# GpSimd's weight splits and rotations in finer pieces: columns of 128 to 256 instead of 256 to 1024

### What is the reference?

```python
def hybrid_layer(x, w_in, w_out, ...):            # first block, two layers
    h = rms_norm(x, g_pre)
    q_h, f_h, i_h, z_h, q_a, k_a, v_a, z_a = split(h @ w_in)
    o_h = rms_norm(hgrn2(q_h, f_h, i_h, lb)) * silu(z_h)      # gated recurrence, 8 heads of 128
    q_a, k_a = rotary(q_a), rotary(k_a)
    o_a = sliding_window_attention(q_a, k_a, v_a, sinks) * silu(z_a)   # 16 heads of 64, window 128
    return x + rms_norm(concat(o_h, o_a) @ w_out)

# second block, two layers, 16 meta tokens ahead of the 1024
    f_in, q, k, v, gate = split(rms_norm(h_res) @ w_in)
    f_out = fourier_mixer(f_in, w_f)              # 4 groups of 128
    q, k = rotary(rms_norm(q)), rotary(rms_norm(k))   # the first 16 of each 64 values are rotated
    o = rms_norm(diff_attention(q, k, v, lam))    # 4 heads, two softmaxes each, all 1040 tokens
    h_res = h_res + (concat(f_out, o) * silu(gate)) @ w_out
```

### Which lines change?

Every split outside the local attention and outside the first block's output weights gets `parts=8`: on 1024 columns that is four casts of 256 and eight subtractions of 128. Before, it was one cast and one subtraction of 1024 in the heads, at the start of the local attention and in the Fourier groups, and two casts of 512 and four subtractions of 256 in the second block's attention and output weights. The rotations of the second block go from four pieces of 260 columns to eight of 130. The first two splits of each layer and all waits and orders stay as they are.

```diff
-    split_in(L * WP_A + h * 2 + j // 2, j % 2, i0 + (h * 4 + j - 2) * 2 + 2)          # head_tile
+    split_in(L * WP_A + h * 2 + j // 2, j % 2, i0 + (h * 4 + j - 2) * 2 + 2, 8)
...
-    split_in(L * WP_A + e0 // 2, 1, i0 + I_HEAD)
+    split_in(L * WP_A + e0 // 2, 1, i0 + I_HEAD, 8)
...
-    split_in(L * WP_A + 1, 0, i0 + 3)
+    split_in(L * WP_A + 1, 0, i0 + 3, 8)
...
-    split_in(L * WP_A + e0 // 2 + 1, 0, i0 + I_HEAD + 2)
+    split_in(L * WP_A + e0 // 2 + 1, 0, i0 + I_HEAD + 2, 8)
...
-    split_in(L * WP_A + e0 // 2 + 1, 1, i0 + I_HEAD + 4)
+    split_in(L * WP_A + e0 // 2 + 1, 1, i0 + I_HEAD + 4, 8)
...
     for gr in range(1, GROUPS):
-        split_in(wp + gr, 0, i0 + 6 * gr - (3 if gr > 1 else 2))
-        split_in(wp + gr, 1, i0 + 6 * gr)
+        split_in(wp + gr, 0, i0 + 6 * gr - (3 if gr > 1 else 2), 8)
+        split_in(wp + gr, 1, i0 + 6 * gr, 8)
...
-    split_in(wp + GROUPS + n // 2, n % 2, used, 4)                                    # split_tile
+    split_in(wp + GROUPS + n // 2, n % 2, used, 8)
...
-    parts = [slice(a, a + T2 // 4) for a in range(0, T2, T2 // 4)]                    # roped2
+    parts = [slice(a, a + T2 // 8) for a in range(0, T2, T2 // 8)]
...
     for n in range(CT2):                                                              # second block's output weights
         if n % 4 < 2:
-            split(wp + GROUPS + 2 * HEADS2 + n // 4, n % 4, WH2[:, n, :], WL2[:, n, :], raw[:, n % 4, :], 4)
+            split(wp + GROUPS + 2 * HEADS2 + n // 4, n % 4, WH2[:, n, :], WL2[:, n, :], raw[:, n % 4, :], 8)
         else:
-            split(L * 2 + n // 4, n % 4, WH2[:, n, :], WL2[:, n, :], raw2[:, n % 4 - 2, 0:D], 4)
+            split(L * 2 + n // 4, n % 4, WH2[:, n, :], WL2[:, n, :], raw2[:, n % 4 - 2, 0:D], 8)
```

### Where does the old version spend its time?

One profiled execution on the slowest core, in us unless ns is written; L12 is line 12 of the kernel. 1 busy time (PEld: TensorE's weight loads), 2 busy tenths in 40 slices (PEclk: granted clock), 3 DMA queues, 4 the chain that ended last, 5 costly groups with the idle time before them and its releaser, 6 DMA issues.

```text
span 3393.2 us, 58287 instructions
## 1 busy us (share of the span) xinstructions
PE 3275.6 (97%) x17920; PEld 2698.5 (80%) x17920; DVE 2024.4 (60%) x5310; ACT 1569.0 (46%) x3221; POOL 1583.5 (47%) x2536
## 2 busy tenths in 40 slices
PE   8999999999999999999999999999998999899988
PEld 6888887666888888887666889978885799788866
DVE  5767775666356767775666354267765333766653
ACT  5545453444255545443444253255654222555643
POOL 6655665545624665655545621233335222333351
PEclk9999999999999999999999999999998999999999
DMA  5111112111221111112111221211112412111124
GB/s 158 38 33 37 31 37 60 47 38 44 98 97 46 38 32 37 35 34 64 44 40 42 100 100 56 71 48 35 46 42 85 153 63 71 43 40 42 46 87 145
DMA packets 217817, 204.15 MB, mean 60 GB/s; under 512 B 17900, under 2 KB 185212, under 8 KB 216968
## 3 DMA queue, kind: packets, MB, share of 16 engines
q1 hardware_dynamic: 197536, 137.80, 14.3%
q0 software_dynamic: 12208, 47.03, 3.9%
q10 hardware_dynamic: 7800, 15.99, 1.4%
HBM read 145.84 MB, written 37.01 MB: 54 GB/s over the span
## 4 chain that ended last, share of the span: by engine, by line
PE 78%; DVE 8%; issue 4%; ACT 3%; POOL 3%; DMA 3%; SPq 1%; DVEq 0%; ACTq 0%; POOLq 0%
PE banks L1080 30%; PE banks L1401 7%; PE banks L1337 5%; PE banks L1228 5%; PE banks L1309 4%; PE banks L1488 3%; PE banks L1423 3%; PE banks L1194 2%; PE banks L1118 2%; PE banks L1216 2%; PE banks L1204 2%; PE banks L1479 1%; POOL H L712 1%; PE banks L1465 1%; PE banks L1362 1%
## 5 line engine op out<-in xcount | busy, mean ns | idle before, releaser
L1080 PE MATMUL banks<-H,whi 128*128 128x512 f32 x3200 | 1037.8, 405 | 4.7 <-ACT VT L1625 3.8
L1080 PEld LDWEIGHTS banks<-H,whi 128*128 128x128 f32 x3200 | 573.2, 188 | 174.5 <-issue 65.2
L1080 PE MATMUL banks<-H,wlo 128*128 128x512 f32 x1600 | 627.2, 392 | 0.0
L709 POOL CAST whi<-raw 128x256 fp32r<-128x256 f32 (+2 forms) x266 | 182.1, 710 | 794.6 <-PE banks L1080 306.6
L712 POOL TENSOR_TENSOR wlo<-raw,whi 128x128 fp32r<-128x128 f32 (+2 forms) x442 | 432.1, 1005 | 12.2
L1401 PE MATMUL banks<-H,whi 128*128 128x346 f32 (+1 forms) x1536 | 376.0, 327 | 2.6 <-ACT VK L1849 1.7
L1080 PEld LDWEIGHTS banks<-H,wlo 128*128 128x128 f32 x1600 | 301.0, 188 | 66.6
L2539 DVE TENSOR_SCALAR_CACHE_REDUCE SP<-banks 128x346 f32<-128x346 f32 (+3 forms) x432 | 201.1, 513 | 241.5 <-PE banks L1466 240.8
L1401 PEld LDWEIGHTS banks<-H,whi 128*128 128x128 f32 x1536 | 267.8, 190 | 9.8 <-issue 5.6
L1785 ACT ACTIVATE SM<-SM,stt 128x256 f32<-128x256 f32 (+1 forms) x256 | 124.9, 489 | 291.1 <-DVE stt L2379 291.1
L2242 DVE TENSOR_TENSOR EX<-EX,QB 128x128 f32<-128x128 f32 (+1 forms) x448 | 252.8, 588 | 2.4 <-issue 0.5
(11 more groups left out here) (317 smaller groups left out, 7341.2 us busy)
## 6 DMA issues: line engine op xcount, KB each, us to landing
raw<-in_w_in SPq DMA_DIRECT2D x148, 512.0 KB, 3.7
raw<-in_w_out SPq DMA_DIRECT2D x64, 256.0 KB, 2.6
XT<-x_resident POOLq DMA_DIRECT2D x18, 512.0 KB, 4.0
x_resident<-XT POOLq DMA_DIRECT2D x18, 512.0 KB, 2.9
raw<-in_w_out SPq DMA_DIRECT2D x18, 512.0 KB, 4.9
RQ<-QR SPq DMA_DIRECT2D x112, 64.0 KB, 2.0
XB<-x_resident POOLq DMA_DIRECT2D x14, 512.0 KB, 4.7
SR<-cat_resident SPq DMA_DIRECT2D x16, 448.0 KB, 3.6
```

The costliest lines, as they stand in the source:

```text
L709: last = nc.gpsimd.tensor_copy(hi[:, a:a + n * min(parts, 2)], src[:, a:a + n * min(parts, 2)])
L1080: last = nc.tensor.matmul(bank(half if bk is None else bk), w[:, slot, k, :], H[:, part, a:a + 512], start=k == 0 and n == 0, stop=k == DT ...
```

### How fast was the old version?

| | us |
|---|---|
| median of three runs | 3394.48 (3386.1 to 3394.51) |
| the profiled execution, its own time | 3395.0 |
| its span, first to last instruction | 3393.2 |
| TensorE busy | 3275.6 |
| VectorE busy | 2024.4 |
| GpSimd busy | 1583.5 |
| ScalarE busy | 1569.0 |

### What was expected?

GpSimd was taken to bound only the second block's output-weight stretches, TensorE nearly everything else. The terms, 13.4 - 1.0 + 1.0 = 13.4 us on 3395.0, gave 3408.4, forecast as 3408; range for 8 in 10: 3396 to 3417.

### What happened to the run time?

Change in run time: +0.39%.

The changed kernel takes 3407.11 us (median of six runs, 3404.55 to 3411.32); the kernel before, run beside it, 3393.63. The ratio is 1.0039, with a 95% interval of 1.0029 to 1.0049: slower by 13.5 us. The prediction was 3408. The profiled execution took 3407.76 us, its span 3405.9.

What follows compares the result with a forecast made beforehand.

Steps and rivals of the forecast that it cites:

- What bounds the kernel: TensorE is busy nearly throughout; GpSimd bounds only the second block's output-weight splits, 41.6 and 40.5 us in the two layers.
- Term (output tiles): Second block's eight output-weight splits per layer, four to eight parts: 0.84 us each, 6.7 us a layer, 13.4 slower in all.
- The rival that GpSimd gets its losses back: Output-weight stretches: shorter pieces collide less with VectorE; 3391 us if all the loss went, 3400 if half; chance 0.2.
- The rival that a cut is nearly free: Where VectorE hinders GpSimd, a piece's fixed part hides; three quarters of the 13.4 us hidden, 3398 us; chance 0.1.
- the estimate from the Trainium skill: Dispatch at 50 cycles and 1.2 GHz: six more instructions cost 0.25 us, the sixteen splits 4.0 us, time about 3398.
- The rival that VectorE's gains reach TensorE in more places: Beyond the first heads, VectorE's shorter instructions give back 3 us a layer elsewhere: 3402 us; chance 0.1.
- Term (first heads): First recurrence head of each layer: TensorE waits less for VectorE, -0.5 us a layer, -1.0 in all; bounds -1.3 to +1.2 a layer.
- Term (start of the attention): Projection splits at the global attention's start overlap more of VectorE's instructions: +0.5 us a layer, 1.0 in all; bounds 0 to 1.0 a layer.
- Terms at zero: Splits around the heads, Fourier splits, other projection splits and rotations: longer on GpSimd but hidden, no time added.
- One sign that I had named against the forecast: Recurrence heads: the prediction is wrong if TensorE begins to wait there for L2242 or L1080's weights.
- The slower rival's clock: Output-weight stretches: longer waits lower the granted clock, 1.5 us a layer, part of a rival at 3412 to 3418; chance 0.15.

Runs made afterwards that it cites:

- later_fine: The kernel before with only the splits of the later recurrence heads and of the first local-attention tiles in eight parts: 3395.28 us, ratio 1.0004.
- second_fine: The kernel before with only the second block's Fourier splits, attention projections and rotations in eight parts, output weights left in four: 3395.98 us, ratio 1.0002.
- first_fine: The kernel before with only the splits around the first recurrence head of each layer in eight parts: 3390.57 us, ratio 0.9992.
- out_fine: The kernel before with only the second block's sixteen output-weight splits in eight parts instead of four: 3407.25 us, ratio 1.004.

### Why was the prediction right, point by point?

*What bounds the kernel.* Shown: the sixteen output-weight splits alone give 13.2 of the 13.5 us, and everything else together gives nothing that can be measured.

*Term (output tiles), 13.4 us.* Measured 13.2. The price of a cut, 0.84 us, came out at 0.82 (4.07 to 4.89), and the assumption that VectorE takes as much as before held: 9.0 us lost with four parts, 9.3 with eight, 9.8 with sixteen. The stretches grew by 6.8 and 7.9 us; the second is more than the term because the stretch before was one of the short ones, of 40.5 and not 41.5 us.

*The rival that GpSimd gets its losses back* is wrong: the losses don't shrink with finer pieces. With coarser ones the loss of a stretch is less (5.2 and 3.1 us), but only three pairs of VectorE's long instructions fall into it instead of five; no run has the same instructions beside coarse and fine pieces. My reading is that an instruction of VectorE gets its turn between two of GpSimd's; with whole pieces there are fewer turns, and VectorE waits longer for each. That agrees with the Trainium skill (SBUF — State Buffer, two separate sides), by which the shared ports are locked for a whole instruction: L2555 takes up to 3.26 instead of 1.30 us beside whole pieces, and the L2242 of 74.03 us ends at 76.37, just after the subtraction beside it. That the lock is the cause is the page's word; the runs show the durations.

*The rival that a cut is nearly free* falls with sixteen parts: 44 us slower than four. By the estimate from the Trainium skill (GPSIMD Engine Reference, 2.1 Instruction dispatch), which is of the dispatch on the cores alone, an instruction more costs 0.04 us; the runs have 0.13 to 0.14 for all that an instruction adds.

*The rival that VectorE's gains reach TensorE in more places* is not borne out: later_fine and second_fine are 1.1 and 1.8 us slower than before, within their intervals, and TensorE's waits for L2555 over the span are 20.8 us in the changed kernel and were 21.3.

*Term (first heads), -1.0 us: mis-sized, and outside its bounds.* The mechanism was right, but I priced it at a part of one wait, at most 1.34 us a layer. Two multiplications of L2242 each met a long subtraction, and a wait hung on each, 1.3 us at L1136 and 0.7 at L1115; I saw the larger one alone. Both went: 2.0 us a layer, 4 in all. By the times first_fine has 3.6 between the medians and 2.7 by the ratio, with 3 us to either side. I also feared that the longer split ahead of the first exponents would cost up to 1.2 us. That does not show: in the changed kernel those exponents start at 52.78 instead of 51.85 us, and TensorE is ahead all the same.

*Term (start of the attention), 1.0 us.* In the trace it is 0.8 to 0.9 us in the first layer (the wait at L1465, 3.2 to 4.0 in the changed kernel and 4.1 in second_fine), and 0.1 to 0.2 in the second. By the times it is too small to see.

*Terms at zero.* The heads, the Fourier stage and the projection splits: later_fine and second_fine are both within 0.3%. The rotations take about 1.7 us more; in the changed kernel the one of the earlier trace rows ends at 2310.23 us, and L1991 starts at 2312.92, so 2.7 of the 3.5 us of cover are left. That is one execution. In second_fine, with the same rotations, VectorE's L2521 falls beside the last pass of this rotation in both layers; the pass takes 5.44 us instead of 3.40, and ScalarE waits for it:

```profile
2315.77 2.11 ACT L1991 CAST QH<-QN 64x1024 fp32r<-64x1024 f32 x2 [1.00 <-POOL QN L946]
```

So the cover was thinner than I took it to be; that it reached TensorE no time shows. One sign that I had named against the forecast did appear in small: TensorE waits 0.2 us a layer for L1080's weights in the first head, where it now arrives earlier.

*Where the first heads' gain went.* 13.2 from the output weights less 3.6 would be some 9.6 us, and the kernel lost 13.5. The parts run alone add up to 13.2 - 3.6 + 1.1 + 1.8 = 12.5 us; each has an interval of 3 to 5 us to either side, so the sum and the whole agree, and more can't be said. With the first heads at what the traces show, -4.0, my sum would have been 10.4 us and the forecast 3405: that 3408 lies within 1 us of the measurement is in part luck. I had expected the gain to be given back at the start of the local attention, where the changed kernel's wait over 500 to 580 us is

```profile
PE banks L1194 <- POOL QR L822: 2.6, 1, 2.6
```

against 0.4 before. But second_fine, which changes nothing ahead of the second block, also has 2.6 there, first_fine 2.0 and out_fine 0.8: that wait varies from one execution to the next.

*The slower rival's clock.* The granted clock of the stretches fell, from 0.85 and 0.87 to 0.80 and 0.83, but while TensorE is ahead of GpSimd there a slow clock costs little. In the 20 us after the last wait, where it would, it is 0.89 and 0.91 in the changed kernel and was 0.88 and 0.91:

```profile
2595.40:2615.40 20.00, 19.73 (x80) 11.47 (x81) 3.12 (x14) 6.21 (x13) 2.89 (x2) 0.89 0.02 5
3271.90:3291.90 20.00, 19.67 (x82) 11.60 (x83) 3.12 (x14) 6.48 (x13) 2.88 (x2) 0.91 0.02 5
```

### What carries over to other kernels?

Piece size is a choice for each place, not for a kernel: where the engine that cuts its work is the bound, every instruction more is paid in full (here 0.13 us, sixteen splits, 13 us), and where another engine on the critical path collides with it, the finer piece can win (here 2 us at the first head of a layer). Price every place where a long instruction meets the critical path, not the one with the largest wait alone. And when a stretch's owner is made faster, ask how long anybody waited for it and whom its longer instructions now hold up: 7 to 8 us less of GpSimd gave 3.3 us a layer.

### What was not expected of the hardware?

Of two engines that collide, VectorE loses the more, the longer GpSimd's pieces are. VectorE's L2555 has these means in the first layer's stretch, beside sixteen, eight, four and two parts and whole pieces; alone it takes 1.30 us:

```profile
L2555 DVE SCALAR_TENSOR_TENSOR SP<-SP,st 128x1040 f32<-128x1040 f32 x5 | 6.5, 1301 | 0.2
L2555 DVE SCALAR_TENSOR_TENSOR SP<-SP,st 128x1040 f32<-128x1040 f32 x5 | 6.8, 1351 | 0.2
L2555 DVE SCALAR_TENSOR_TENSOR SP<-SP,st 128x1040 f32<-128x1040 f32 x5 | 8.3, 1652 | 0.2
L2555 DVE SCALAR_TENSOR_TENSOR SP<-SP,st 128x1040 f32<-128x1040 f32 x3 | 6.4, 2120 | 0.1
L2555 DVE SCALAR_TENSOR_TENSOR SP<-SP,st 128x1040 f32<-128x1040 f32 x3 | 6.5, 2171 | 0.1
```

Beside whole pieces single ones lie between 1.30 and 3.26 us. GpSimd's loss hardly depends on its pieces while the same five pairs of L2554 and L2555 fall into the stretch: 9.0 to 9.8 us, whether the subtraction's pieces are of 64 or of 256 columns. With pieces of 512 and 1024 it is 5.2 and 3.1 us for three pairs, 1.7 and 1.0 a pair instead of 1.8 to 2.0, with VectorE's few shorter instructions left out; by this only whole pieces make a collision clearly cheaper for GpSimd.
